# Reordering the first projection, gate and router products, and a ninth weight buffer in a hybrid attention / mixture-of-experts layer

### What does this kernel compute?

```python
D_MODEL, SEQ, N_EXPERTS, TOP_K = 1024, 256, 32, 4
...
h = rms_norm(x, mix_norm[l])
proj = h @ w_in[l]                       # fox q,k,v | 8 forget gates | gdn q,k,v | 4+4 gates | z
...
x = x + jnp.concatenate([o_fox, o_gdn], axis=-1) @ w_out[l]
x = x + memory_cross_attention(rms_norm(x, xattn_norm[l]), rms_norm(mem, mem_norm[l]), ...)
x = x + moe_ffn(rms_norm(x, moe_norm[l]), ...)

def moe_ffn(h, w_router, b_router, w_gate_up, b_gate_up, w_down, b_down):
    logits = (ht @ w_router) + b_router
    top_val, top_idx = lax.top_k(logits, TOP_K)
    top_w = jax.nn.softmax(top_val, axis=-1)
    combine = jnp.sum(jax.nn.one_hot(top_idx, N_EXPERTS) * top_w[..., None], axis=1)
    for e in range(N_EXPERTS):
        gu = ht @ w_gate_up[e] + b_gate_up[e]
        gate = jnp.minimum(gu[:, :D_EXPERT], SWIGLU_LIMIT)
        up = jnp.clip(gu[:, D_EXPERT:], -SWIGLU_LIMIT, SWIGLU_LIMIT)
        act = (up + 1.0) * (gate * jax.nn.sigmoid(SWIGLU_ALPHA * gate))
        y = y + combine[:, e:e + 1] * (act @ w_down[e] + b_down[e])
```

### What was edited?

The first weight load no longer waits for `x`; the first projection (`fq`) precedes the gate product. The gate product and the router product take the 32 columns of their weights as stationary operand, four chunks of the contraction in four groups of 32 columns, and a second small product with a stacked identity (`stack`) adds the four groups. The router weights are multiplied by the norm's gain once, and the router's input is the transposed residual row before its norm; the root enters as a factor on the logits. The first gather is made in parts of 2, 2 and 4 chunks, and the combine weights are made after the first two. `hT` and `mixT` share one buffer, which becomes the ninth weight buffer (`rowsT`), filled after the second logits; the job loop has three jobs in each turn.

```diff
-RING = 8
+RING = 9
-WARM_UP = 24
+WARM_UP = 22
...
-        hT = sb("hT", [P, KD, T])
-        mixT = sb("mixT", [P, KD, T])
+        rowsT = sb("rowsT", [P, 4096])
...
-            return (early, kvx)[s - OWN][:, :]
+            return (early, kvx, rowsT)[s - OWN][:, :]
...
             for tb in range(TB):
                 load(xs[:, tb, :], x[0, P * tb:P * tb + P, :], s_x[tb])
-            for tb in range(TB):
-                sp.wait_ge(s_x[tb], 16)
             pre_fill(0)
...
-            for m, name in ((6, "vx3"), (2, "qx3"), (7, f"xO{XH - 1}"), (0, "xo1"), (1, "xo3")):
+            for m, name in ((6, "vx3"), (2, "qx3"), (7, f"xO{XH - 1}"), (0, "xo1"), (1, "xo3"), (8, "lg1")):
...
+            step(pool.memset(eps[:, :], EPS))
             step(pool.memset(ident[:, :], 0.0))
-            step(pool.memset(eps[:, :], EPS))
...
-            for i, g in enumerate((mem_norm, xattn_norm)):
-                load(gains[:, 1 + i, :], g[0].rearrange("(p k) -> p k", k=KD), s_par)
...
             root_mean_squares(xs, junk, 2, [[(s_x[tb], 16)] for tb in range(TB)])
+            for i, g in enumerate((mem_norm, xattn_norm)):
+                load(gains[:, 1 + i, :], g[0].rearrange("(p k) -> p k", k=KD), s_par)
...
-            act.wait_ge(s_gv, 2)
-            act.wait_ge(*free_of("gate0"))
-            act.wait_ge(*free_of("gate1"))
+            project("fq", fqT, range(2), [None, None], 0)
+            b = bank_of(act, "gk")
+            read(act.activation(gpre, b[:, 0:T], ACT.Copy), "gk")
+            act.wait_ge(s_gv, 1)
+            act.wait_ge(*free_of("gate"))
...
-            project("fq", fqT, range(2), [None, None], 0)
...
-            residual("xo", range(3))
-            norm_rows(xs, hn, 4, [0], pairs=True)
-            turned("h3T", hT, 3, range(2))
-            residual("xo", [3])
-            norm_rows(xs, hn, 4, [1], pairs=True)
-            turned("h3T", hT, 3, range(2, 4))
...
+            residual("xo", range(3))
+            for i in range(3):
+                copied(i)
+            row_root(0)
+            permuted(0)
+            choose(0)
+            residual("xo", [3])
+            copied(3)
+            row_root(1)
+            choose(1)
+            permuted(1)
+            dve.wait_ge(s_sel, 2)
...
+                if first:
+                    first_gathered(0)
+                    first_gathered(1)
+                    weights(0)
+                    weights(1)
+                    dve.wait_ge(s_comb, 2)
...
-            pe.wait_ge(s_par2, 32)
...
-            for tb in range(TB):
-                b = into(pe, f"gate{tb}")
-                for k in range(KD):
-                    ins = M.matmul(b[:, 0:16], hT[:, k, P * tb:P * tb + P], wsm[:, k, :], start=(k == 0), stop=(k == KD - 1))
-                filled(ins, f"gate{tb}")
...
             channel_banks(pre_w(pe, 0), hT, "fq")
+            pe.wait_ge(s_par2, 32)
+            pe.wait_ge(s_const, 1)
+            b = into(pe, "gk")
+            for k in range(KD):
+                g = slice(32 * (k % 4), 32 * (k % 4) + 32)
+                ins = M.matmul(b[g, 0:T], wsm[:, k, :], hT[:, k, :], start=(k < 4), stop=(k >= 4))
+            filled(ins, "gk")
             turn_rows(mn, "mT", 3)
-            pe.wait_ge(s_const, 1)
+            evacuated("gk")
+            b = into(pe, "gate")
+            for tb in range(TB):
+                ins = M.matmul(b[:, 16 * tb:16 * tb + 16], gpre[:, P * tb:P * tb + P], stack[:, 0:16], start=True, stop=True)
+            filled(ins, "gate")
...
             b = into(pe, "xo3")
             for k in range(KD):
-                if k == KD // 2:
-                    turn_rows(hn, "h3T", 7, range(2), whole=True)
+                if k == 2:
+                    turn_raw(0)
+                    turn_raw(1)
+                    turn_raw(2)
+                if k == 6:
+                    pe.wait_ge(s_wr, 1)
+                    logit_parts(0, 0)
+                    logit_parts(0, 1)
                 ins = M.matmul(b[:, :], mixT[:, k, P:T], w[:, k, :], start=(k == 0), stop=(k == KD - 1))
...
+            logits(0)
+            logit_parts(1, 0)
+            job_biases(bgu0, [0])
+            turn_raw(3)
+            job_biases(bgu0, [1])
+            job_biases(bgu0, [2])
+            logit_parts(1, 1)
             job_biases(bgu0, [3]).then_inc(j_bias, 1)
+            logits(1)
...
-            turn_weights()
-
-            evacuated("h3T2")
-            gather(0, [0])
-            pe.wait_ge(s_bdn, 16)
-            evacuated("cT")
-            down_biases(0)
+            pe.wait_ge(s_hn, 8)
+            pe.wait_ge(j_sel, 4)
+            first_gather(0)
+            first_gather(1)
             job(0, 0, first=True)
-            jobs(0, PAIRS // 2 - 1)
+            jobs(0, PAIRS // CYCLE - 1)
```

More of the change, by code:

```diff
@@ L151, in layer_kernel @@
         vx = cut(kvx, 2048, TB, D)
+        hT = cut(rowsT, 0, KD, T)
+        mixT = cut(rowsT, 2048, KD, T)
         mn = cut(early, 0, TB, D)
@@ L166, in layer_kernel @@
         fo = cut(work, 5376, TB, FH * FD)
+        gpre = cut(work, 4608, T)
         fcs = work[0:FH, 3072:3072 + T]
@@ L207, in layer_kernel @@
         WT = cut(work, 7168, TB, P)
+        lks = cut(work, 7168, TB, P)
         Sel = cut(work, 7424, TB, P)
@@ L273, in layer_kernel @@
         plan_next(*[f"xT{i}" for i in range(4)])
-        plan_next("gate0", "gate1")
         plan_next("fq0", "fq1")
+        plan_next("gk", "gate")
         plan_next(*[f"mT{i}" for i in range(4)])
@@ L329, in layer_kernel @@
         plan_next(*[f"h3T{i}" for i in range(4)])
-        for name, bank in (("lg0", 4), ("lg1", 5), ("rank0", 4), ("rank1", 5), ("cT", 4), ("bd0", 5), ("bd1", 4),
+        plan("lk0", 4)
+        plan("lk1", 5)
+        for name, bank in (("lg0", 6), ("lg1", 7), ("rank0", 4), ("rank1", 5), ("cT", 4), ("bd0", 5), ("bd1", 4),
                            ("bd2", 5), ("bd3", 4), ("cnt", 7)):
@@ L485, in _ @@
                 load(x_gain[:, i, :], g[0].rearrange("(j p) -> p j", p=P))
-            load(wr[:, :, :].rearrange("p (q k) n -> p q k n", k=2), w_router[0].rearrange("(q p k) n -> p q k n", p=P, k=2))
+            load(wr[:, :, :], w_router[0].rearrange("(k p) n -> p k n", p=P))
+            load(gains[:, 4, :], moe_norm[0].rearrange("(k p) -> p k", p=P))
             for f in range(1, 4):
@@ L522, in _ @@
                 expert_fill(0, 0, m, 0)
[L523 to L526, removed]
+            for p in range(1, CYCLE):
+                job(0, p, p)
+            with sp.Fori(1, PAIRS // CYCLE) as i:
+                for p in range(CYCLE):
+                    job(i, p, CYCLE * i + p)
+            job(PAIRS // CYCLE, 0, PAIRS - 1)
             sp.wait_ge(s_flag, 1)
@@ L529, in _ @@
             with sp.If(more > 0):
[L530 to L533, removed]
+                for r in range(1, ROUNDS):
+                    with sp.Fori(0, PAIRS // CYCLE) as i:
+                        for c in range(CYCLE):
+                            cycles, p = divmod(PAIRS * r + c, CYCLE)
+                            job(i + cycles, p, CYCLE * i + c)
+                    cycles, p = divmod(PAIRS * r + PAIRS - 1, CYCLE)
+                    job(cycles, p, PAIRS - 1)
                 store(ROUNDS * PAIRS)
@@ L551, in keep @@
                                         pattern=pattern, channel_multiplier=mult))
+            step(pool.memset(eps[:, :], EPS))
             step(pool.memset(ident[:, :], 0.0))
-            step(pool.memset(eps[:, :], EPS))
             keep(ident[:, :], [[-1, P]], 0, 1, 1.0, ALU.not_equal)
             pool.memset(ones[:, :], 1.0).then_inc(s_ident, 1)
+            step(pool.memset(wsm[:, :, 16:32], 0.0))
+            step(pool.memset(stack[:, :], 0.0))
+            for g in range(4):
+                keep(stack[:, :], [[-1, 32]], -32 * g, 1, 1.0, ALU.not_equal)
             step(pool.memset(prefix[:, :], 1.0))
@@ L631, in _, with root_mean_squares @@
             squares = [0]
-            def root_mean_squares(src, junk, cols, arrived):
-                for tb in range(TB):
+            def root_mean_squares(src, junk, cols, arrived, blocks=range(TB)):
+                for tb in blocks:
                     for s, v in arrived[tb]:
@@ L823, in _ @@
             root(rs[:, 7:8], eps[:, 0:1], 1.0)
-            root_mean_squares(xs, cut(work, 2048, TB, D), 4, [[free_of(f"xo{tb}"), free_of(f"xo{2 + tb}")] for tb in range(TB)])
+            for tb in range(TB):
+                root_mean_squares(xs, cut(work, 2048, TB, D), 4, [[free_of("xo0"), free_of("xo2")], [free_of("xo1"), free_of("xo3")]],
+                                  [tb])
+                b = bank_of(act, f"lk{tb}")
+                read(act.activation(lks[:, tb, :], b[:, 0:P], ACT.Copy), f"lk{tb}")
             for tb in range(TB):
@@ L850, in jobs @@
                 with act.Fori(i0, i1) as i:
-                    job(i, 1)
+                    for p in range(1, CYCLE):
+                        job(i, p)
                     job(i + 1, 0)
```

(100 more changed lines are left out.)

59 lines of the change are left out of this document (33 added, 26 removed).

### Where does the old version spend its time?

How to read it: one execution, slowest core, us unless ns; L and a number is a source line. 1 busy time by engine, 2 the same in 40 slices (tenths; PEclk the granted TensorE clock), 3 DMA queues, 4 the chain that set the end, 5 groups by cost and what they waited for, 6 DMA issues and landing times.

```text
span 1327.5 us, 14298 instructions
## 1 busy us (share of the span) xinstructions
PE 1231.3 (93%) x5746; PEld 620.4 (47%) x5746; DVE 340.2 (26%) x661; ACT 157.3 (12%) x293; POOL 35.9 (3%) x63
## 2 busy tenths in 40 slices
PE   8999989999999999989899898988899898988988
PEld 7778787548553343433334243433434243433423
DVE  2447673220143030220203031120303022120303
ACT  3243211012210000000000010000001000000001
POOL 3110130000000000000000000000000000000000
PEclk7999999999979999999999999999999999999999
DMA  7614520261828999999999999999999999999994
GB/s 237 230 65 136 166 79 1 64 263 54 343 105 348 426 426 428 427 428 429 428 429 426 428 428 429 429 428 427 428 429 429 427 428 430 427 428 428 428 425 205
DMA packets 54491, 445.25 MB, mean 335 GB/s; under 512 B 10872, under 2 KB 10904, under 8 KB 29752
## 3 DMA queue, kind: packets, MB, share of 16 engines
q1 hardware_dynamic: 51416, 444.69, 80.8%
q10 hardware_dynamic: 3040, 0.08, 0.1%
HBM read 443.68 MB, written 1.07 MB: 335 GB/s over the span
## 4 chain that ended last, share of the span: by engine, by line
PE 66%; DMA 29%; ACT 2%; DVE 1%; issue 1%; SPq 0%; ACTq 0%; DVEq 0%
PE ps L1829 17%; DMA ring<-in_w_gate_up_dram 14%; DMA kvx<-in_w_gate_up_dram 14%; PE ps L1785 12%; PE ps L1297 9%; PE ps L1737 5%; PE ps L1744 4%; PE ps L1304 4%; PE ps L1525 2%; PE ps L1576 2%; ACT work L839 1%; PE ps L1380 1%; PE ps L1490 1%; PE ps L1812 1%; PE ps L1501 1%
## 5 line engine op out<-in xcount | busy, mean ns | idle before, releaser
L1785 PE MATMUL ps<-ring,work 128*64 128x512 f32 x1536 | 357.3, 621 | 45.8 <-DMA ring<-in_w_gate_up_dram 45.8
L1785 PEld LDWEIGHTS ps<-ring,work 128*64 128x64 f32 x1536 | 117.5, 142 | 283.3 <-issue 261.5
L1829 PE MATMUL ps<-ring,work 128*64 128x512 f32 x768 | 170.1, 595 | 14.5 <-ACT work L839 14.5
L1231 DVE TENSOR_SCALAR work<-ps 128x512 f32<-128x512 f32 x32 | 22.1, 691 | 589.9 <-PE ps L1785 589.9
L1785 PE MATMUL ps<-early,work 128*64 128x512 f32 x256 | 114.1, 599 | 14.9 <-DMA kvx<-in_w_gate_up_dram 14.9
L1785 PE MATMUL ps<-kvx,work 128*64 128x512 f32 x256 | 114.5, 600 | 0.0
L1829 PEld LDWEIGHTS ps<-ring,work 128*64 128x64 f32 x768 | 59.1, 137 | 108.3 <-issue 98.2
L1297 PE MATMUL ps<-hT,ring 128*128 128x256 f32 x384 | 86.4, 386 | 1.6 <-DVE hT L899 1.6
L836 ACT ACTIVATE work<-work 128x512 f32<-128x512 f32 x32 | 20.2, 630 | 548.7 <-DVE work L1231 548.7
L1297 PEld LDWEIGHTS ps<-hT,ring 128*128 128x128 f32 x384 | 74.0, 194 | 12.8 <-issue 2.7
L1785 PEld LDWEIGHTS ps<-early,work 128*64 128x64 f32 x256 | 34.5, 138 | 87.7 <-issue 87.7
(11 more groups left out here) (288 smaller groups left out, 1026.6 us busy)
## 6 DMA issues: line engine op xcount, KB each, us to landing
ring<-in_w_gate_up_dram SPq DMA_DIRECT2D x96, 2048.0 KB, 26.6
ring<-in_w_down_dram SPq DMA_DIRECT2D x48, 2048.0 KB, 26.8
early<-in_w_gate_up_dram SPq DMA_DIRECT2D x16, 2048.0 KB, 23.4
kvx<-in_w_gate_up_dram SPq DMA_DIRECT2D x16, 2048.0 KB, 27.8
early<-in_w_down_dram SPq DMA_DIRECT2D x8, 2048.0 KB, 26.9
kvx<-in_w_down_dram SPq DMA_DIRECT2D x8, 2048.0 KB, 31.3
ring<-in_w_in_dram SPq DMA_DIRECT2D x7, 2048.0 KB, 8.5
ring<-in_w_xkv_dram SPq DMA_DIRECT2D x4, 2048.0 KB, 10.0
```

The source lines that it names most:

```text
L1231: V.tensor_scalar(gS[:, a, :], ps[a][:, :], LIMIT, None, ALU.min).then_inc(j_g, 1)
L1785: ins = M.matmul(ps[b][r, :], hgT[:, k, r], w[a][:, kk, WIDE * b:WIDE * b + WIDE], start=False, stop=(k == KD - 1))
L1829: ins = M.matmul(ps[4 + b][r, :], actT[:, k, r], w[a][:, kk, WIDE * b:WIDE * b + WIDE], start=(k == 0), stop=(k == KF - 1))
```

### How long did it take before?

| | |
|---|---|
| time, median of 3 runs (lowest to highest) | 1328.25 us (1326.95 to 1328.85) |
| profiled execution: time / span | 1329.26 / 1327.5 us |
| TensorE busy | 1231.3 us (93%) |
| VectorE / ScalarE / GpSimd busy | 340.2 / 157.3 / 35.9 us |
| mean granted TensorE clock | 0.973 |
| read from HBM | 443.68 MB |
| one expert weight load | 2048.0 KB |
| chain that ended last | TensorE 66%, DMA 29% |

### Did it help?

New time over old: 0.9918, so faster.

| | before | after |
|---|---|---|
| time, median (lowest to highest) | 1327.6 us (1326.63 to 1328.85), 4 runs | 1316.76 us (1316.05 to 1317.35), 4 runs |
| ratio, 95% interval | | 0.9918 (0.99 to 0.9935) |
| profiled execution: time / span | 1329.26 / 1327.5 us | 1316.79 / 1315.1 us |
| TensorE busy; mean granted clock | 1231.3 us; 0.973 | 1215.5 us; 0.980 |
| chain that ended last | TensorE 66%, DMA 29% | TensorE 67%, DMA 28% |

The kernel is 10.8 us faster; the forecast was 19. Four moments of the two profiled executions tell where the 12.4 us of span come from. The first is the start of the last three full output banks of the cross-attention, the second that of the first expert product, the third the issue of the first load into a buffer that the first job has spent.

What follows compares the result with a forecast made beforehand. From about 403 us on, expert weight loads at 428 GB/s were taken to set the pace. Start 5, router 9 and ninth buffer 4.9 us sum to 19 us off 1328.25: 1309 us predicted, range 1301 to 1319.

Steps and rivals of the forecast that it cites:

- The expert stage follows the release of the first buffers plus what is left to load: Expert stage: loads set the pace from about 403 us; the end follows the first buffer release plus what remains to load.
- The start, forecast at 5 us: Kernel start: first projection starts near 13 us, not 21.61; late gate values cost about 2 us; about 5 us remain.
- The router, forecast at 9 us: Last output bank's end to first expert product: 19.3 us should shrink to 10 to 11 us, about 9 us saved.
- The ninth buffer, forecast at 4.9 us: Expert weight loads: one more 2048 KB is loaded while queues would idle, so 4.9 us less to load afterwards.
- The way to a slower end, a lower clock in the expert stage: Expert stage: clock falls as to 0.81 around the router, 53 us of TensorE work becomes 66, about 1420 us; slower 0.03.

### Why the kernel got 10.8 us faster, and not 19

The gain is made at the start of the kernel and, less surely, by the ninth buffer. With the old start put back alone the kernel took 1322.36 us, 5.6 us more than the changed one (1316.76 us). With only the first load into the ninth buffer held back it took 1319.81 us, 3.1 us more. With the old router put back alone it took 1316.78 us: the largest part of the diff brought nothing. The three make 8.7 of the 10.8 us. But the kernel before took 1329.03 us beside these three, and 1327.6 us beside the changed kernel; by the ratios to it they give 5.2, 0.8 and -1.5 us, so that by the times only the start stands clear of the noise. The changed kernel with eight buffers was not run. The time lies in the range of 1301 to 1319 us that was given with the forecast, near its slow end: nearly half of the forecast sum, the router's 9 us, did not come.

- **The expert stage follows the release of the first buffers plus what is left to load: right, but the first release alone does not settle it.** The loads ran at 428 GB/s from 560 to 800 us in both kernels, with TensorE busy 216.47 of 240 us in the changed one. With the router's work in another order the first expert product came 4.5 us earlier relative to the output banks, and the kernel took 1313.14 us, 3.6 us less. But with the old router put back the first release came 2.8 us later (394.67 us against 391.83), and the kernel took the same time: what counts as well is whether the loads run on behind that release.

- **The start, forecast at 5 us: right in its size, not in its parts, so in part by luck.** I expected 9 us from the earlier first projection and 2 us back from gate values that come too late for the decay rows. That wait did not come: the gate values were ready at 37.7 us, and the product ahead of the decay rows ended at 38.96. What the undoing shows is 5.6 us. Some 3 us hang on asking for the first weights before the input has landed: with this alone undone the kernel took 1319.95 us, 3.2 us more, and in its profile the first release came 2.5 us later. The order of the gate product and ScalarE's earlier start, which the forecast did not name, share the rest. The two profiles alone would have said 9.3 us, but part of this was the clock: the gate product took 6.98 us in the profile of the kernel before and 5.37 us in that of the kernel with the old start put back.

- **The router, forecast at 9 us: this step failed; no gain of it shows.** I had counted the pieces that got shorter and not the order in which two engines work them off. The trace agrees that the products got shorter: the first block's logits took 1.87 us of TensorE before and 0.64 us plus a 0.30 us sum after, both at the full clock. The Trainium skill, TensorEngine Tiling (Array Packing), section "Performance Considerations", has this form as the swap of stationary and streaming operand for 32 columns, with a factor of four; the trace shows 2.9 without the sum and 2.0 with it. But three things stood in the way. VectorE added the last output bank to the rows only behind the whole choice of the first block, 2.4 us after the bank was done. TensorE had two stretches of bias products of 2.07 us each ahead of the second logits. And the gather "in parts" was no shorter for the first job, since both early parts, 3.75 us, precede it in TensorE's order. With the first two put in another order the kernel took 1313.14 us, 3.6 us less than the changed one, with the gather still at the lower clock. The clock has a share of its own in this chain: with the router of the changed kernel the way from the last output banks to the first expert product took 47.1 us in one profile and 45.5 us in another, and the gather takes 3.75 us at the lower clock where as many products of the same shape take 2.05 us right behind, at the full one.

- **What the router still gained up to the first release it lost right behind it.** The turn of the combine weights and one more of the bias products had been moved behind the first quarter of the first job. They lengthened the way to the second quarter from 2.97 us (402.13 to 405.10) to 4.59 us (391.81 to 396.40). By the end of that quarter the first two loads were through, and the queues had nothing to load: 1.85 us of loading were missing there, 0.6 us with the old router. With the combine weights and both bias products moved behind the second quarter the gap vanished, and the kernel took 1314.15 us, 2.6 us less.

- **The ninth buffer, forecast at 4.9 us: the mechanism was right, the size was about 3 us.** Where the loads had no such gap (the old router put back, or the bias work moved), 919.9 and 920.1 us passed from their resumption to the end, against 925.3 us before: 5.2 to 5.4 us less, which bears out the 4.9 us of the load. In the changed kernel it was 923.3 us: there the gap costs up to 1.85 us, and in the profiled execution the last quarter of a gate and up product, partly at the lower clock, costs 1.5 us. With the early load held back it was 926.1 us, 2.8 us more, near the 3.1 us by which the time grew.

- **The way to a slower end, a lower clock in the expert stage: it did not come.** The granted clock was 0.98 from 560 to 800 us, before and after.

### What carries over to other kernels?

Where loads set the pace, as here, two moments count: when the first buffer comes free, and whether the next one is free before the queues run dry; work that is moved off the way to the first can land on the way to the second. A chain over two engines is not shortened by shorter pieces if an in-order engine does something else first: read in the trace, for each link, what its engine did between the moment its input was ready and its start. And two profiles compare two executions with their clocks: only the part undone alone, and timed beside its baseline, says what it is worth.

### What did the runs show of the hardware?

The granted clock fell and rose at different moments in executions with the same instructions at that place. The first projection, the same work with the same start, took 14.05 us in the profile of the changed kernel and 15.74 us in that of the kernel with another router order. The first expert product, behind the same old router, took 7.09 us in the kernel before and 8.61 us in the changed kernel with that router put back. The Trainium skill, TensorE: Matmul & The Clock Gate, section "What's actually happening", says of the number of slow matmuls at a kernel's start that "it's run-variable". In these traces the first 8 us stood at the full clock (1.00), and the variation came later in the kernel, with 1 to 2 us each time.

A longer wait of TensorE did not always bring the fall. Behind a wait of 1.91 us for the first weights (the other router order) the clock was 0.64 from 12 to 16 us; behind one of 2.33 us (the ninth buffer's first load held back) it stayed at 1.00. Near the end of the kernel, behind a wait of 2.71 us for the weights (the changed kernel) the first matmuls took 1.09 us each; behind one of 2.70 us (the bias work moved) they took 0.61 us.
